# Conditioning units in pairs, loaded two weight units later in the stream

### What is the reference?

```python
D_MODEL = 2048
DEPTH = 2
...
    c_act = jax.nn.silu(c)
    for l in range(DEPTH):
        mod = c_act @ w_ada[l] + b_ada[l]
        sh1, sc1, g1, sh2, sc2, g2 = jnp.split(mod, 6, axis=-1)
        hn = _rmsnorm(x, norm1_g[l]) * (1 + sc1[:, None]) + sh1[:, None]
        m, S_gla, S_ret, h_lru, b_lru = _token_mixers(hn, ...)
        x = x + g1[:, None] * m
        hn = _rmsnorm(x, norm2_g[l]) * (1 + sc2[:, None]) + sh2[:, None]
        f, b_ffn = _conv_ffn(hn, st_ffn_conv[l], ffn_w_up[l], ffn_conv_w[l], ffn_conv_b[l], ffn_w_down[l])
        x = x + g2[:, None] * f
```

### What was edited?

The numbers in the lists of `supers` tell how many A units stand at each weight unit from the super's first on. They now stand in pairs. A unit's mark, at which TensorE uses it, stays behind its weight unit `w`; its place in the stream of loads moves to just ahead of weight unit `w + 2`. A mark gets its unit's index once that is known, and the readers of `MARKS` are fitted to that.

```diff
--- before.py
+++ after.py
@@ -31,6 +31,7 @@
 FULL = ((0, 128), (128, 128))
 LOOK = 4
 LAG = 2
+AHEAD = 2
 
 
 ADA_COLS = 1024
@@ -110,6 +111,7 @@
 
 
 
+
     panels, grans, marks = {}, [], []
     units = [("A", 0, k, k + 1) for k in range(KC * FIRST)]
     count, n = len(units), 0
@@ -119,10 +121,10 @@
 
             supers = []
             if (l, half) == (0, 0):
-                supers = [((0, 4), 0, (1,) * 14 + (2,)), ((0, 5), 16, (1,) * 14 + (2,))]
-                supers += [((0, 6 + j), 32 + 13 * j, (1, 1, 2) * 4) for j in range(6)]
+                supers = [((0, 4), 0, (0, 2) * 7 + (2,)), ((0, 5), 16, (0, 2) * 7 + (2,))]
+                supers += [((0, 6 + j), 32 + 13 * j, (0, 2, 2) * 4) for j in range(6)]
             elif half == 1 and l + 1 < DEPTH:
-                supers = [((l + 1, s), 21 * s, (1, 1, 1, 1, 0) * 4) for s in range(SUPERS)]
+                supers = [((l + 1, s), 21 * s, (0, 2, 0, 2, 0, 2, 0, 2, 0, 0) * 2) for s in range(SUPERS)]
             beside = {}
             for (of, s), first, per in supers:
                 k = 0
@@ -136,7 +138,12 @@
                 panels[p.kind, l, p.i] = p
             order = [(p, u) for u in range(KC // 4) for p in some[:2]]
             order += [(p, u) for p in some[2:] for u in range(p.nk // 4)]
+            later = []
             for w, (p, u) in enumerate(order):
+                while later and later[0][0] <= w - AHEAD:
+                    _, a, mark = later.pop(0)
+                    marks[mark] += (len(units),)
+                    units.append(a)
                 units.append(("W", p, u, len(grans) + 2))
                 for c in (4 * u, 4 * u + 2):
                     grans.append((p, c, len(units) - 1))
@@ -144,8 +151,11 @@
                 for kind, of, x in beside.pop(w, []):
                     if kind == "A":
                         count += 1
-                        units.append(("A", of, x, count))
-                    marks.append((len(grans), kind, of, x, count, len(units) - 1))
+                        later.append((w, ("A", of, x, count), len(marks)))
+                    marks.append((len(grans), kind, of, x, count))
+            for _, a, mark in later:
+                marks[mark] += (len(units),)
+                units.append(a)
             assert not beside, (l, half, sorted(beside))
     return panels, grans, units, marks
 
@@ -627,7 +637,7 @@
 
             def ada_rows(to):
                 while marks[0] < len(MARKS) and MARKS[marks[0]][0] <= to:
-                    _, kind, _, x, count, _ = MARKS[marks[0]]
+                    _, kind, _, x, count = MARKS[marks[0]][:5]
                     if kind == "A" and x % KC == KC - 1:
                         act.wait_ge(ada_used, count)
                         A(ROWS[:], PS[:, 7, 0:256], ACT.Copy).then_inc(rows_ready, 1)
@@ -922,7 +932,7 @@
 
             def ada_rows(to):
                 while marks[0] < len(MARKS) and MARKS[marks[0]][0] <= to:
-                    _, kind, l, s, _, _ = MARKS[marks[0]]
+                    _, kind, l, s = MARKS[marks[0]][:4]
                     if kind == "M":
                         turned[0] += 1
                         dve.wait_ge(mod_done, turned[0])
@@ -1342,8 +1352,9 @@
 
             def ada(to):
                 while marks[0] < len(MARKS) and MARKS[marks[0]][0] <= to:
-                    _, kind, _, x, _, u = MARKS[marks[0]]
+                    _, kind, _, x = MARKS[marks[0]][:4]
                     if kind == "A":
+                        u = MARKS[marks[0]][5]
                         if x % KC == 0 and turned[0]:
                             pe.wait_ge(mod_free, turned[0])
                         ada_unit(u, 7, x % KC)
```

### What did one profiled run look like?

How to read it: one execution, slowest core, us unless ns; L and a number is a source line. 1 busy time by engine, 2 the same in 40 slices (tenths; PEclk the granted TensorE clock), 3 DMA queues, 4 the chain that set the end, 5 groups by cost and what they waited for, 6 DMA issues and landing times.

```text
span 3685.4 us, 58409 instructions
## 1 busy us (share of the span) xinstructions
PE 3470.7 (94%) x24056; PEld 3149.5 (85%) x24056; DVE 1927.1 (52%) x3745; ACT 1396.0 (38%) x2432; POOL 97.5 (3%) x159
## 2 busy tenths in 40 slices
PE   5899998898999999999999999898889999999998
PEld 1678876687888888888888999877889999999997
DVE  1344443556655445544554555537576646664664
ACT  0333332423433233333333544334254434443443
POOL 1000010001000000000000000100000000000000
PEclk7899998998999999999999999999999999999999
DMA  9676665743677667777775444434334454444443
GB/s 321 220 216 209 200 206 165 239 150 92 217 221 230 219 223 222 224 228 223 224 222 161 113 124 121 115 91 150 107 114 149 149 153 147 153 149 149 150 141 106
DMA packets 484122, 646.40 MB, mean 175 GB/s; under 512 B 25742, under 2 KB 427514, under 8 KB 483528
## 3 DMA queue, kind: packets, MB, share of 16 engines
q1 hardware_dynamic: 473472, 608.51, 52.7%
q0 software_dynamic: 10384, 34.16, 3.3%
HBM read 628.09 MB, written 14.49 MB: 174 GB/s over the span
## 4 chain that ended last, share of the span: by engine, by line
PE 85%; DMA 5%; DVE 4%; ACT 2%; issue 2%; DVEq 1%; ACTq 0%; POOL 0%; SPq 0%; POOLq 0%
PE PS L1310 83%; DMA RAW<-in_w_ada 2%; PE PS L1314 2%; DMA RAW<-in_w_in 1%; DVE WLO L886 1%; DMA RAW<-in_ffn_w_up 1%; PE PS L1327 1%; ACT WHI L601 1%; DVEq L877 1%; DMA RAW<-in_ffn_w_down 1%; DVE CY L1116 0%; DMA RAW<-in_w_out 0%; DVEq L900 0%; DVE TMP L1095 0%; DVEq L880 0%
## 5 line engine op out<-in xcount | busy, mean ns | idle before, releaser
L886 DVE TENSOR_TENSOR WLO<-RAW,WHI 128x512 fp32r<-128x512 f32 x1584 | 1044.0, 689 | 1217.6 <-ACT WHI L601 1201.7
L601 ACT ACTIVATE WHI<-RAW 128x512 fp32r<-128x512 f32 x1584 | 955.5, 627 | 1619.9 <-PE PS L1310 787.7
L1310 PE MATMUL PS<-HH,WHI 128*128 128x320 f32 (+1 forms) x4384 | 1405.4, 321 | 89.7 <-DVE WLO L886 55.9
L1310 PE MATMUL PS<-HL,WHI 128*128 128x320 f32 (+1 forms) x4384 | 1371.4, 313 | 0.0
L1310 PE MATMUL PS<-HH,WLO 128*128 128x320 f32 (+1 forms) x4384 | 1370.6, 313 | 0.0
L1310 PEld LDWEIGHTS PS<-HH,WHI 128*128 128x128 f32 (+1 forms) x4384 | 832.4, 190 | 187.4 <-issue 120.5
L1310 PEld LDWEIGHTS PS<-HL,WHI 128*128 128x128 f32 (+1 forms) x4384 | 833.0, 190 | 0.0
L1310 PEld LDWEIGHTS PS<-HH,WLO 128*128 128x128 f32 (+1 forms) x4384 | 831.7, 190 | 0.0
L1310 PE MATMUL PS<-MH,WHI 128*128 128x320 f32 x1920 | 616.0, 321 | 46.4 <-DVEq L900 27.0
L1310 PE MATMUL PS<-ML,WHI 128*128 128x320 f32 x1920 | 601.1, 313 | 0.0
L1310 PE MATMUL PS<-MH,WLO 128*128 128x320 f32 x1920 | 600.7, 313 | 0.0
(11 more groups left out here) (266 smaller groups left out, 1762.7 us busy)
## 6 DMA issues: line engine op xcount, KB each, us to landing
RAW<-in_w_ada SPq DMA_DIRECT2D x384, 512.0 KB, 4.5
RAW<-in_ffn_w_up SPq DMA_DIRECT2D x352, 512.0 KB, 3.6
RAW<-in_ffn_w_down SPq DMA_DIRECT2D x176, 512.0 KB, 3.8
RAW<-in_w_in SPq DMA_DIRECT2D x160, 512.0 KB, 3.9
RAW<-in_w_out SPq DMA_DIRECT2D x64, 512.0 KB, 3.7
RAW<-in_w_in SPq DMA_DIRECT2D x32, 384.0 KB, 4.1
ST<-in_state_gla POOLq DMA_DIRECT2D x8, 576.0 KB, 7.7
out_gla_s<-ST POOLq DMA_DIRECT2D x8, 576.0 KB, 4.2
```

What stands on the lines that cost most here:

```text
L601: A(WHI[:, g % 4], RAW[:, u % 4, c % 4:c % 4 + 2, :], ACT.Copy).then_inc(hi_ready, 1)
L886: V.tensor_tensor(WLO[:, g % 4], RAW[:, u % 4, c % 4:c % 4 + 2, :], WHI[:, g % 4].bitcast(f32), ALU.subtract).then_inc(split_ready, 1)
L1310: return nc.tensor.matmul(out, w, x, start=start, stop=stop)
```

### How fast was the old version?

| | before |
|---|---|
| time, median of 3 runs | 3692.32 us |
| profiled execution, its time | 3687.15 us |
| profiled execution, its span | 3685.4 us |
| mean granted TensorE clock | 0.962 |
| PE busy | 3470.7 us (94%) |
| DVE busy | 1927.1 us (52%) |
| ACT busy | 1396.0 us (38%) |
| matmuls PS<-RAW,CACT (conditioning) | 3072 records, 253.2 us busy |
| PE idle before those matmuls | 36.4 us, 32.8 of them for the DMA RAW<-in_w_ada |
| the chain that ended last | 85% PE, 5% DMA, 4% DVE |

### What did the forecast say?

TensorE was taken to bound the kernel where most of the conditioning's beside-work runs. From 3692.3 us, minus 33 (FFN merges), minus 13 (mixer merges), plus 7 (loss), it forecast 3653 us, 3640 to 3673 in 8 cases of 10.

### Faster or slower?

Faster: a run takes 1.7% less time than it did.

The changed kernel took 3628.56 us (median of 4 runs, 3622.44 to 3633.3) against 3689.56 us for the kernel before in the same sessions: a ratio of 0.983, 95% interval 0.9811 to 0.9849. That is 61 us saved, where 39 us were forecast. The profiled execution has a span of 3627.1 us, against 3685.4 us.

A forecast was written before the change was run, and what follows sets the result against it.

The forecast's parts named there:

- The price of a group: On TensorE: a single unit costs 0.77 us, a pair's second unit adds 0.43 us, so a merged pair saves 0.34 us.
- The FFN: FFN of layer 0: 192 groups before and 96 after, 96 x 0.34 = 33 us saved.
- all of the merges' gain would lie on the path: FFN of layer 0: TensorE busy 376.11 of 380 us, so all 33 us of the merges shorten the kernel.
- The loss by just-in-time loads: Late second loads of mixer pairs, up to 1 us, and stretches where TensorE waits for DVE anyway: 5 to 8 us off.
- The strongest way to the other side: TensorE waits about 0.7 us at nearly all 160 groups: 112 us against 46 saved, 3758 us; chance of slower 0.05.
- the sum: Whole kernel: 3692.3 - 33 (FFN merges) - 13 (mixer merges) + 7 (loss) = 3653 us.
- the ring's timing: Four slots, loads landing in 4.5 us: some us to spare in the FFN, on time or up to 1 us late in the mixer.
- DVE and ACT split weights with time to spare: FFN of layer 0: TensorE bounds the kernel, while DVE and ACT have time to spare; no size given.
- the merges, 46 us: Layer 0: 33 us from 96 merges in the FFN and 13 us from 38 in the mixer.

### Why was the prediction wrong: the later place of the loads was taken as a risk alone?

**The main cause.** The change saved 61 us (3689.56 to 3628.56 us), where 39 us were forecast, and it takes both halves of it. Merging single conditioning units into pairs is worth 0.33 us a merge, 45 us for 134 merges, but only if the weight loads do not come late; loading the conditioning units later keeps the weight loads on time. Two kernels were each measured against 3688.53 us for the kernel before. With the pairs alone, loaded at their old place, it got only 11.3 us faster (3677.24 us); with the later loads alone, units single, 25.6 us (3662.93 us). The two add up to 37 us, and together they gave 61 us: each half is worth more when the other is there.

**The price of a group was right.** The prediction read from the trace that a single unit costs TensorE 0.77 us and a second one behind it 0.43 us, so 0.34 us a merge. With the changed kernel's loads left alone and the pairs of the FFN used apart again, the FFN stretch grew by 31.4 us for 96 more groups: 0.33 us each. It is a cost of TensorE's own, since its idle time there stayed at 11.3 us. So TensorE's busy share of 99% in this stretch did not mean that nothing could be taken from that stretch: the change between the fp32r weight matmuls and the float32 conditioning ones is counted as busy.

**The FFN was nearly right, but not for the reason given alone.** It was forecast to give 33 us by its 96 merges and gave 36.5 us (1112.25 to 1075.76): 31.9 us less busy time, which is the merges, and 4.6 us less idle time, mostly waits for split weights (4.1 us in 7 waits before and none after). With the pairs loaded at their old place the same 96 merges took only 6.4 us off this stretch. That all of the merges' gain would lie on the path was true only because the weight loads came earlier too, and of that the prediction had no account.

**The loss by just-in-time loads was about right.** The prediction added 5 to 8 us for pairs that stand one weight unit apart in the mixer, whose second load waits for a slot until shortly before its use (up to 1 us late, it said), and for stretches where TensorE waits for DVE anyway. Against later loads with single units, pairs raised TensorE's idle time in the mixer stretch from 56.9 to 64.8 us, by 7.8 us; 10.0 us of waits for conditioning loads stand there, in 15 waits of up to 1.8 us, where the kernel with singles loaded later has 3.5 us and the kernel before 0.3 us. The strongest way to the other side, 0.7 us of waiting at nearly every group, did not come: the FFN has no such wait.

**The step that failed** was the sum's silence on what the later place removes: its gain stood at nothing, and it measured about 24 us (25.6 us by the time of the kernel with later loads alone, 24.2 us in its two stretches of layer 0). The prediction named the later place only as a risk: it took the ring's timing as a question of whether the conditioning loads would still come in time, and never asked what they had been holding up. It had also begun from "DVE and ACT split weights with time to spare", which is right for their busy shares (52% and 38%) and wrong for when their operands came. In the kernel before, a conditioning unit keeps its slot until TensorE has used it, while a weight unit gives its slot back when it is split, up to two weight units earlier. SyncE issues in order, so a conditioning load that waits for its slot also holds back the weight load behind it. The sign was in the trace: in the FFN stretch SyncE stood 473.9 us before conditioning loads until TensorE had freed a slot, and ACT waited 581.0 us for weight loads, at 212 of 528 splits. With the conditioning units moved behind the next weight unit, singles kept, SyncE's wait fell to 296.1 us and ACT's to 46.1 us at 26 splits, and the kernel took 16.9 us less in the mixer and 7.3 us less in the FFN. The conditioning units' slots were not held much shorter (11.3 us at the median before, 10.1 us then); the weight loads were issued earlier against their use, and also landed sooner (4.3 us at the median against 4.9 us). More of this reached TensorE in the mixer, where its waits for split weights fell from 27.3 us to 18.4 us. That the splits have less in hand there, because ACT and DVE also serve the mixers' own jobs, is likely but was not tested.

**The account, from the profiles of layer 0.** Later loads: 16.9 us in the mixer and 7.3 us in the FFN. Merges on top of them: 3.5 us in the mixer (38 merges are worth 12.5 us, and most of the difference is the 7.8 us of new idle time) and 29.2 us in the FFN (96 merges, 32 us). Together that is 56.9 us of the 58.3 us between the spans. The prediction had the merges, 46 us, and a loss of 7 us; the 24 us of the later loads are what it lacked. Taken in the other order the shares are others: 11 us for the pairs, and then 49 us for loading them later (3677.24 to 3628.56 us).

**Why pairs at the old place fail.** A pair frees two slots at once. The trace of the kernel with pairs loaded at their old place shows four 512 KB loads issued within 2 us of each other once a pair was used, the conditioning pair ahead of two weight units, and the first weight load reaching ACT 6.8 us after its issue. Such bursts of four come 46 times in its FFN stretch and in none of the other kernels' (median landings 3.8, 4.8, 6.3 and 7.3 us in order of issue). TensorE waited 23.5 us in that stretch for split weights, in 32 waits, against 4.1 us before. I had expected the FFN to keep its gain with the pairs at their old place; that was wrong, since I had counted one load's landing time and not that of one among four. The page "DMA: Bandwidth & Descriptors" of the Trainium skill (Rules for kernel authors) says that DMAs started from different engines all share the same 16 DMA engines and interleave; all loads of the ring come from one engine here, so no run tests that. The same section advises to issue a DMA early and wait for it late. The conditioning loads here show the other side of that rule: in a ring that is served in order, the conditioning unit, placed early, held its slot longer than a weight unit (medians of the FFN before: 11.3 and 7.2 us), and one place further on in the order it made the kernel 25.6 us faster.

**What stays open.** In the mixer TensorE was 15.9 us less busy after the full change, and 38 merges are worth 12.5 us of that; with the later loads alone it was 4.6 us less busy with the same matmuls. Part of this may be its granted clock, which was 0.94 in the stretch before and 0.95 after the full change; no run here separates it from the waits. That single loads later and pairs later both help the mixer by about 17 to 20 us rests on one profile of each, and the 3.5 us that the pairs add there is hardly more than the 2.5 us by which this stretch differed between two kernels with the same mixer program.

### What carries over to other kernels?

When several kinds of data share one in-order ring of buffers, ask of each kind how long it holds its slot and what stands behind it in the queue; a kind that is held until its last use belongs late in the stream, as far as its landing time allows. Only one step of this was tried here, and in the mixer TensorE then waited 3.5 us for the moved loads with single units and 10.0 us with pairs. The sign is not TensorE's idle time alone but the waits of the engine that prepares its operands: hundreds of microseconds for loads, mostly hidden, show how thin the reserve is, and what can surface once TensorE gets faster. Small matmuls of another kind among a long run of matmuls are worth bunching if the loads can follow, and their price is read as the distance from the last matmul ahead to the second one behind.

### What did the runs show of the hardware that was not expected?

Leaving a run of fp32r matmuls for a group of float32 ones and coming back once more cost 0.33 us of TensorE time (31.4 us for 96 more groups with the same matmuls), and the profile counts it as busy: from the last weight matmul to the second behind the group pass 1.06 us with a single unit and 1.49 us with a pair. Of four loads of 512 KB issued within 2.2 us by one engine, each landed later than the one ahead: medians 3.8, 4.8, 6.3 and 7.3 us from its own issue, over 46 bursts, where the median of the same stretch in the kernel before was 4.9 us and the longest 7.4 us.
